# A decoder trunk on eight cores: an extra room for weights, and the order of work at the end of the attention

### What is the reference?

```python
# x (1, 512, 1024) float32, D = 1024, 16 heads of 64, two layers
for i in range(2):
    h = rms_norm(x, mixer_norm_w[i])
    if i == 0: x = x + forgetting_attention(h, w_in, b_f, w_out)
    else:      x = x + spatial_gating_mixer(h, w_in, ln_g, ln_b, w_s, b_s, w_out)
    x = x + swiglu_ffn(rms_norm(x, ffn_norm_w[i]), ffn_w_in[i], ffn_w_out[i])
return rms_norm(x, final_norm_w)

def forgetting_attention(h, w_in, b_f, w_out):
    q, k, v, f_logit = split(h @ w_in)
    c = cumsum(log_sigmoid(f_logit + b_f))
    s = q @ k.T / 8 + c[t] - c[s]              # causal, per head
    return (softmax(s) @ v) @ w_out

def spatial_gating_mixer(h, ...):              # chunks of 128 positions
    u, v = split(gelu(h @ w_in))
    return (u * (tril(w_s) @ layer_norm(v) + b_s)) @ w_out

def swiglu_ffn(h, w_in, w_out):                # hidden width 2816
    g, u = split(h @ w_in)
    return (silu(g) * u) @ w_out
```

### Which lines change?

A further room, "mixing", is added: 8 KB per partition behind the room "queries", where the second half of the queries lay and where later the sums' rows and the mixing weights (sum_rows, wsT) lie. Its first load waits for the scores of all 16 heads, and its last item comes before sv. The room "hidden0" is given out five items later. By the plan, load 29 goes to the new room, and loads 30 to 60 each wait for an item one earlier than before; 63 to 67 are in rooms that item 48 to 52 left, where 63 was in hidden0 and 64 to 67 waited for items 48 to 51; hidden0 now takes 68, and from 69 on the waits are those of before. On TensorE the half k=0 of item 12 moves ahead of the scores of head 15, and the half k=0 of item 13 ahead of the second spread_inverse.

```diff
 ROOM = {..., "queries": (9.5, N_ITEMS), "inputs0": (FIRST["ao"] - 1, 23), "inputs1": (FIRST["ao"] - 1, 31),
-        "hidden0": (FIRST["sv"] - 1, N_ITEMS)}
+        "mixing": (FIRST["ao"] - 0.5, FIRST["sv"] - 1), "hidden0": (FIRST["sv"] + 4, N_ITEMS)}
...
         room_at["queries"] = top[0]
         top[0] += 4 * ITEM
+        room_at["mixing"] = top[0]
         sum_rows = place("sum_rows", [G + 1, G * OWN])
...
+                elif SLOT[n] == "mixing":
+
+                    sp.wait_ge(s_done, H)
                 elif SLOT[n] == "hidden0":
 
                     sp.wait_ge(x1_done, 4)
...
-                scores(h)
                 if h == H - 1:
                     attention_out_part(0, 0)
-                elif h % 2 and h >= 3:
+                scores(h)
+                if h % 2 and 3 <= h < H - 1:
                     weigh((h - 3) // 2)
                 if h >= 1:
                     turn(h - 1)
...
             weigh(PAIRS - 2)
             attention_out_part(0, 1)
             turn(H - 1)
+            attention_out_part(1, 0)
             pe.wait_ge(s_shifted, H)
             spread_inverse(1)
-            attention_out_part(1, 0)
             weigh(PAIRS - 1)
             attention_out_part(1, 1)
             attention_out_plain()
```

### What did one profiled run look like?

The page is one execution under the profiler, slowest core; times in us unless marked ns, Lnnn a source line. Parts: engine busy times, 40 slices in busy tenths (PEclk is TensorE's granted clock), DMA queues, the critical chain, the costliest instruction groups (busy, mean ns, idle before and its releaser), DMA issues.

```text
span 414.5 us, 4935 instructions; the slowest of 8 cores (411.9 to 414.5 us)
## 1 busy us (share of the span) xinstructions
PE 392.8 (95%) x1922; PEld 267.0 (64%) x1922; DVE 225.3 (54%) x270; ACT 217.9 (53%) x279; POOL 43.6 (11%) x42
## 2 busy tenths in 40 slices
PE   8989999999999899999999999989999899999684
PEld 8868878887877566788878887763543344443222
DVE  2895757773654568899988888794100300000004
ACT  5944437676564877977778677844120421122002
POOL 2531000312111100000000000164050000000000
PEclk9999999999999999999999999999999899999997
DMA  8999999973330999999999999999999999999960
GB/s 201 320 323 329 333 325 272 311 257 103 101 103 0 249 291 273 279 334 283 285 319 335 341 335 338 331 330 337 342 333 332 335 337 332 340 336 315 341 219 25
DMA packets 19801, 116.31 MB, mean 281 GB/s; under 512 B 2610, under 2 KB 3011, under 8 KB 6724
## 3 DMA queue, kind: packets, MB, share of 16 engines
q1 hardware_dynamic: 19040, 114.89, 86.5%
q10 hardware_dynamic: 740, 1.12, 0.9%
HBM read 115.75 MB, written 0.26 MB: 280 GB/s over the span
## 4 chain that ended last, share of the span: by engine, by line
PE 72%; DVE 10%; DMA 10%; ACT 4%; issue 2%; SPq 1%; ACTq 0%; DVEq 0%
PE bank L1196 14%; PE bank L1198 14%; PE bank L1197 14%; PE bank L1508 11%; DMA raw<-w_out 8%; PE bank L1519 5%; PE bank L1529 3%; DVE wl L845 3%; DMA x_in<-x_all 2%; PE bank L1337 2%; ACT wh L563 2%; PE bank L1328 1%; DVE xl L877 1%; DVE wl L833 1%; PE bank L1585 1%
## 5 line engine op out<-in xcount | busy, mean ns | idle before, releaser
L845 DVE TENSOR_TENSOR wl<-raw,wh 128x2048 fp32r<-128x2048 f32 x24 | 54.7, 2288 | 8.8 <-ACT wh L563 8.7
L563 ACT ACTIVATE wh<-raw 128x2048 fp32r<-128x2048 f32 x24 | 45.9, 1915 | 8.4 <-PE bank L1198 5.5
L1508 PE MATMUL bank<-raw,h_own 128*64 128x512 f32 x192 | 46.6, 618 | 1.2 <-DVE h_own L871 1.2
L845 DVE TENSOR_TENSOR wl<-raw,high 128x2048 fp32r<-128x2048 f32 x16 | 36.5, 2288 | 4.1 <-ACT high L563 4.1
L563 ACT ACTIVATE high<-raw 128x2048 fp32r<-128x2048 f32 x16 | 30.6, 1919 | 4.3 <-PE bank L1198 4.3
L1135 DVE TENSOR_TENSOR xT<-xT,bank 128x256 f32<-128x256 f32 x4 | 1.7, 422 | 54.4 <-PE bank L1585 54.4
L1196 PE MATMUL bank<-wl,hT 128*128 128x512 f32 x68 | 27.7, 407 | 1.2 <-DVE wl L845 0.9
L1149 DVE TENSOR_TENSOR aT<-bank,sg 128x128 f32<-128x128 f32 x11 | 3.2, 292 | 46.7 <-ACT sg L807 46.7
L1508 PEld LDWEIGHTS bank<-raw,h_own 128*64 128x64 f32 x192 | 12.6, 140 | 22.3 <-issue 20.1
L1196 PE MATMUL bank<-xl,wh 128*128 128x512 f32 x64 | 26.4, 413 | 0.0
L1198 PE MATMUL bank<-wh,hT 128*128 128x512 f32 x64 | 25.3, 396 | 0.0
(11 more groups left out here) (260 smaller groups left out, 824.9 us busy)
## 6 DMA issues: line engine op xcount, KB each, us to landing
raw<-w_in SPq DMA_DIRECT2D x30, 1024.0 KB, 19.0
raw<-w_out SPq DMA_DIRECT2D x15, 1024.0 KB, 8.9
raw<-w_su SPq DMA_DIRECT2D x7, 1024.0 KB, 12.9
raw_high<-w_in SPq DMA_DIRECT2D x6, 1024.0 KB, 10.7
raw<-w_q SPq DMA_DIRECT2D x4, 1024.0 KB, 23.5
raw<-w_k SPq DMA_DIRECT2D x4, 1024.0 KB, 27.8
raw<-w_ao SPq DMA_DIRECT2D x4, 1024.0 KB, 14.8
raw<-w_sv SPq DMA_DIRECT2D x4, 1024.0 KB, 10.3
```

The lines of the kernel that those rows point to most:

```text
L563: nc.scalar.activation(hi_of(n), raw_of(n), ACT.Copy).then_inc(w_hi, 1)
L845: nc.vector.tensor_tensor(lo_of(n), raw_of(n), hi_of(n).bitcast(F32), ALU.subtract).then_inc(w_lo, 1)
L1508: ins = nc.tensor.matmul(bank[b][side(kk % 2), :], h_own[:, kk, :], piece(raw_of(n), k), start=kk < 2, stop=kk >= KD - 2)
```

### What were the times without the change?

| | before |
|---|---|
| time, median of 3 | 417.1 us |
| the profiled execution | 416.48 us, slowest core's span 414.5 us |
| TensorE busy | 392.8 us (95%) |
| VectorE, ScalarE busy | 225.3 us, 217.9 us |
| HBM read | 115.75 MB, 280 GB/s over the span |
| TensorE waiting for out1 items' loads (L1519), all in all | 3.9 + 1.3 + 0.9 us |

### What was predicted before the run?

Bound taken: the queue of weight transfers, short of room late in the attention. One item earlier, 3.1 us, less the queue's loss, gives 2.5 us, with about nothing on the engines: 414.6 us, between 413.2 and 416.6 us.

### What happened to the run time?

About level: a run takes 0.35% less time than it did.

The change makes the kernel faster: 415.43 us (median of 7 runs, 414.91 to 416.63) against 417.1 us, ratio 0.9965 with a 95% interval of 0.9949 to 0.9981, which is 0.8 to 2.1 us. The profiled execution took 415.55 us; its cores' spans are 409.4 to 413.6 us, where those of before were 411.9 to 414.5 us. Lines of code in the profile stand four higher than before (L1196 is now L1200).

The account below looks back on a forecast made before the run.

Parts of the forecast that it names:

- What bounds the kernel: Late in the attention transfers lack room and the end waits on the queue: one item moved early gains 3.1 us.
- The load into the new room: At the end of the attention, load 29 starts when the last scores are done, 2.7 us ahead of before.
- What the queue fails to turn into bytes: Before 220 us the queue fails to turn part of the earlier issue into speed, leaving 2.5 us of 3.1.
- The engines: Around the last scores and inverse sums, about nothing: idling of 1.24 us becomes some 2 us, about 1 us is filled.
- The late room: hidden0 opens at item 68 instead of 63; five loads wait one item longer, but the six-deep queue does not empty.
- Slack at the end: At the end TensorE has room, having waited 6.1 us in all for output weights.
- The way to the other side: Later scores shift the whole feed-forward stage and its loads by some 2 us, giving 418 us; slower had chance 0.06.

### Why was the prediction right in its direction and its range?

The change was forecast to bring 2.5 us (414.6 us, between 413.2 and 416.6 us); it brought 1.7 us (415.43 us against 417.1 us, ratio 0.9965, 0.9949 to 0.9981). The main cause of the gain is the new room: with the rooms alone, and TensorE's order as before, the kernel takes 0.9914 of the time (413.5 us). The new order costs: alone it takes 1.0039 (418.7 us). That the time still fell within the range is partly luck: the gain was forecast as that of the room less a loss in the queue, 2.5 us, with nothing for the order; the room gave 3.6 us and the order took 2.1 us of it back. Two terms were off, in opposite directions.

**What bounds the kernel.** Forecast: transfers stand still late in the attention for want of room, and the end waits on the queue, so one item (1.05 MB) moved early is worth 3.1 us at 337 GB/s. Borne out. With the rooms alone 1.02 MB more had come in by 281 us, mean of the cores, while the engines' busy times from 135 to 180 us stayed the same to 0.2 us, and the gain, 3.6 us with an interval of 2.6 to 4.5 us, holds the 3.1. It rests on two runs; the same rooms with the late room given out at item 63, six runs on another chip, took 0.9922 of the time. The rates from 220 to 365 us, 327 to 340 GB/s in the mean over the cores, differ by less than 4 GB/s in any stretch between the kernels, the two of the faster chip aside. The Trainium skill ("DMA: Bandwidth & Descriptors", section "Bandwidth") puts the limit of one core at about 358 GB/s when both cores of an HBM domain stream; in these stretches the traces stay some 5 to 9% under it.

**The load into the new room.** Forecast: 2.7 us ahead of where it was. In the profile after the load is issued at 142.5 us, where the end of item 12's use, which it used to wait for, came at 144.1 us before: 1.6 us, since the last scores, at the lower clock on that core, ended later than forecast. On the three cores that kept their clock it was issued 1.7 to 2.6 us ahead of the same core before, on the other five 0.6 to 2.0 us. It mattered little: with the rooms and item 12's half alone ahead of the last scores, which delays this load in the same way, 77.06 MB had come in by 281 us, against 77.16 MB with the rooms alone.

**What the queue fails to turn into bytes.** Forecast: some 0.6 us, lost ahead of 220 us. This term was mis-sized: with the rooms alone nothing is lost, 273, 329 and 311 GB/s in the three stretches of 15 us from 135 us, where before there were 276, 268 and 298.

**The engines.** Forecast: about nothing, since 0.8 us more idling ahead of item 12's half and 1 us less behind it cancel out. This is the step that failed. It counted the idle time, and neither what TensorE's clock does behind it nor what ScalarE does behind the inverse sums:

- Item 12's half waits for the low part of the outputs, and TensorE idles 2.04 us instead of 1.24 us. Behind it the granted clock fell to its lower level, 1.2 GHz, for some 3 us on five of eight cores; the 1.24 us of before were followed by no drop on any. From the start of item 12's half to the turning of the tokens (the transposes with which the feed-forward layer begins) a core that dropped took 19.73 us (139.33 to 159.06 us), one that did not 18.94 us (139.96 to 158.90 us): 0.8 us. In the end this drop hardly shows: with the rooms and item 12's half alone, the five cores that dropped had spans of 407.2 to 410.8 us and the three that did not 407.3 to 411.3 us.
- The inverse sums come behind item 13's half. ScalarE's copy of them starts at 148.93 us instead of 146.80 us; the split of item 15 is queued behind that copy, and VectorE reaches the sums x (the tokens plus the attention's output) 1.34 us later (158.32 against 156.98 us). TensorE idles 1.47 us there instead of 0.50 us, and the clock fell again, on four of eight cores. From the first product of the feed-forward layer to its fifth item a core that dropped took 13.44 us (160.69 to 174.13 us), one that did not 11.97 us (160.53 to 172.50 us): 1.5 us. This drop shows in the bytes: the cores had moved the same by 165 us, and by 180 us the four that dropped here had 43.7 MB, the other four 44.3 MB.

So from the beginning of the first idle time to the turning of the tokens the order costs 0.7 us on a core that keeps its clock (2.04 + 18.94 = 20.98 us against 1.24 + 19.07 = 20.31 us before, where the 19.07 us run from the last scores at 138.64 us to the turning at 157.71 us), and 0.7 + 0.8 + 1.5 = 3.0 us up to the fifth item of the layer on one that drops twice. A run is timed by its slowest core: in the profiled execution the four cores that dropped twice have spans of 412.3 to 413.6 us, the other four 409.4 to 411.3 us, and the shortest is that of the core that dropped only after the first idle time. While loads are paced by the items' use, a slower TensorE also slows them: by 165 us the change was 0.64 MB ahead of the kernel before, in the mean over the cores, and by 180 us 0.33 MB. The waits seem to cost bytes by themselves too: by 281 us the four cores without the second drop had 76.7 MB, those with it 76.2 MB, and with the rooms alone it was 77.2 MB. The Trainium skill ("TensorE: Matmul & The Clock Gate", section "Part 1: The HAM clock gate") says that the array runs at 1.2 GHz when it has been idle and gets 2.4 GHz back by activity, and that the moment at which it does varies from run to run. The trace agrees on the two levels and on the way back: behind the idle time products started 0.43 us apart instead of 0.23 us, and after some 3 us of work the distance was 0.23 us again. Which core drops varied too: with the same idle times on all eight, only some did. With small products put into both idle times, and the order as changed, the clock stayed at 1.00 on all cores and the ratio was 0.9943 against 0.9965. The direction fits, but the intervals overlap and the two ratios come from different chips. That the idling brought the drops is shown; how the loss of 2.1 us divides between the clock and the waits stays open. On a core that dropped at the second idle time the bytes point to about half for each.

**The late room.** Forecast: giving it out five items later does not empty the queue. Borne out as far as the runs can tell: loads issued there still took 14 us to land after the change (19.4 us before), the rates of 255 to 281 us stay at 330 GB/s, and giving the room out early again with the rooms alone made no difference that shows (0.9922 against 0.9914, on two chips).

**Slack at the end.** Forecast: TensorE, which waited 6.1 us for output weights, has room to take them earlier. Borne out: the mean over the cores fell from 6.2 to 3.2 us with the change. But the second feed-forward layer started at 326.3 us instead of 324.2 us. The way to the other side, the first feed-forward layer shifted by some 2 us with the loads that it paces, happened: its first product came 1.35 us later (160.69 against 159.34 us, slowest cores) and its fifth item 2.8 us later (174.13 against 171.30 us). It was priced at 418 us, which is about what the order alone gives (418.7 us), and the room more than paid for it.

### What carries over to other kernels?

Where a kernel ends on its stream of weights, an extra room opened while loads are still paced by use is worth an item's transfer time, and it can be read off as bytes moved by a fixed moment. A reordering that trades idle times on TensorE is not to be summed by their lengths alone: look at what the granted clock did behind each, on every core, and follow what the moved work releases on the other engines, down to the next item in their own order. A drop is not yet a cost: compare the bytes and the spans of cores with and without it. Here one drop of 3 us showed in neither, and another of the same length in both. When a change has two parts, time each alone; here one gained twice what the whole did.

### What was not expected of the hardware?

An idle time of 1.24 us on TensorE at 137 us dropped the clock on none of the eight cores; 2.04 us at the same place dropped five of eight, and 1.47 us ahead of the turning of the tokens four of eight. It is no fixed outcome: in the kernels that had the same idle times with other rooms or only one of the halves moved, the first dropped five of eight and three of four cores, the second three of four and none of four. Each drop lasted some 3 us at half the clock, with the array busy throughout. Eight and six small products of ones in the two gaps, 1.95 and 1.50 us long, kept the clock on all cores.
